# A two-layer decoder trunk in float32: the end of the kernel, the first load of weights, and the order of some weight splits

### Which function is being tuned?

```python
def _rmsnorm(x, g):
    y = x * lax.rsqrt(jnp.mean(x * x, axis=-1, keepdims=True) + EPS)
    return y * g
...
for l in range(DEPTH):
    xn = _rmsnorm(h, norm_mix[l])
    q_s, k_s, v_s, q_r, k_r, v_r, g_r = _project(xn, w_in[l], pos)
    o_swa = _swa_attend(...)        # softmax over a window of 128, with sinks and a bias
    o_ret, state = _retention(...)  # 4 heads, decay per head, rotary phase
    o_ret = o_ret * lax.rsqrt(mean(o_ret * o_ret) + EPS) * silu(g_r)
    h = h + concat([o_swa, o_ret]) @ w_o[l]
    a, b = split(_rmsnorm(h, norm_ffn[l]) @ w_gate_up[l])
    h = h + (silu(a) * b) @ w_down[l]
y = _rmsnorm(h, norm_final)
```

### What does the change do?

- **End.** In the last layer, the last pair of residual tiles is added tile by tile; ScalarE squares each tile, and TensorE sums those two squares over partitions itself, added to the sum that GpSimd made of the others. ScalarE multiplies the residual by the final gains as the tiles come, VectorE multiplies by the reciprocal root in four operations of 1152 columns instead of sixteen of 288 with both factors. The table of the root is loaded ahead of the last loop, the low parts that nobody reads are left out, as are two chunks that were loaded and split after the last round. GpSimd's loop over layers is written out.
- **Start.** The first piece of activations is loaded from ScalarE's queue behind the gains, and the weights are then first on theirs. All pairs of the first round take the same form: the high part from x times gain at once, and the low part from x, gain and high part.
- **Scores.** VectorE splits chunk 7 of a group's first round before the first scores instead of behind them; ScalarE splits one chunk more before the exponentials.
- **First silu.** Both engines split the last two chunks of the round before the first silu (ScalarE), or before the multiplication behind it (VectorE).

```diff
...
@@ -327,8 +326,6 @@
         @block.sync
         def _(sp):
-            load_x(sp, 0)
-
             def load_round(r, w, layer, n, kt0=0, sizes=FULL, chunks=4):
                 kt = kt0
                 for s in range(chunks):
@@ -359,7 +356,6 @@
                     for n, sizes in enumerate(DOWN_ROUNDS):
                         load_round(r0 + R_DOWN + i * 3 + n, w_down, layer, i, 16 * n, sizes)
-            load_round(DEPTH * ROUNDS, w_in, 0, 0, chunks=2)
         @block.scalar
@@ -411,6 +407,7 @@
             nc.scalar.preload_act_table(ACT.Square)
             act.dma_start(gains[:], gainsT).then_inc(gains_loaded, 16)
+            load_x(act, 0)
             load_x(act, 1)
             load_x(act, 2)
             act.dma_start(cst[:, 0:FIRST_COLS], tables[:, 0:FIRST_COLS]).then_inc(setup_consts, 16)
@@ -419,25 +416,13 @@
             act.dma_start(cst[:, FIRST_COLS:], tables[:, FIRST_COLS:]).then_inc(consts_loaded, 16)
             act.wait_ge(gains_loaded, 16)
-            def first_pair(j):
-
-                act.wait_ge(x_loaded[piece_of(j)], 16)
-                if j % 2 == 0:
-                    pair_hi(2 * j, 0)
-                    return
-                own = setup_xg[:, j - 1:j + 1, :]
-                for c in range(2):
-                    nc.scalar.activation(setup_xg[:, j - 1 + c, :], x_res[:, 2 * j + c, :], ACT.Copy,
-                                         scale=gains[:, 0, 2 * j + c:2 * j + c + 1])
-                act.drain()
-                nc.scalar.activation(xg_hi[:, 2 * j:2 * j + 2, :], own, ACT.Copy).then_inc(xg_hi_ready, 1)
-
             def first_squares(i):
                 part = slice(4 * i, 4 * i + 4)
                 nc.scalar.activation(setup_squares[:, part, :], x_res[:, part, :], ACT.Square).then_inc(sq_ready, 2)
             for j in range(8):
-                first_pair(j)
+                act.wait_ge(x_loaded[piece_of(j)], 16)
+                pair_hi(2 * j, 0)
                 split(0, j, j + 1)
             split(1, 0, 2)
             first_squares(0)
@@ -494,7 +479,7 @@
                             src.rearrange("p h (b t) -> p b h t", b=2), ACT.Copy)
                     ins.then_inc(q_staged, 1)
                     split(r, GLEAD, 8)
-                    split(r + 1, 0, 1)
+                    split(r + 1, 0, 2)
                     def exponentials(h):
@@ -516,7 +501,7 @@
                                              scale=s[:, 1:2]).then_inc(probs_ready, 1)
                     exponentials(0)
-                    split(r + 1, 1, 4)
+                    split(r + 1, 2, 4)
                     normalise(0)
                     exponentials(1)
                     split(r + 1, 4, 6)
@@ -641,9 +626,12 @@
                     if not first:
                         split_on(r)
                         split(r + 1, LEAD, 4)
+                    else:
+                        split(r + 1, GLEAD, 8)
                     act.wait_ge(ffn_gate, n + 1)
                     nc.scalar.activation(pair_tmp[:], pair_tmp[:], ACT.Silu).then_inc(ffn_silu, 1)
-                    split(r + 1, GLEAD if first else 4, 8)
+                    if not first:
+                        split(r + 1, 4, 8)
                     split(r + 2, 0, LEAD)
                     act.wait_ge(hid_ready32, n + 1)
                     steady(act)
@@ -656,20 +644,46 @@
                     gate_up(i + KT // 2, hid_hi[:, bass.ds(i * 2, 2), :])
                 split(r0 + R_DOWN, LEAD, LEAD + 1)
-                with act.Fori(0, 4) as i:
+                last = layer == DEPTH - 1
+
+                def down_pair(i, c, ends=False):
+                    r = r0 + R_DOWN + i * 6 + 3 * c
+                    t = i * 4 + 2 * c
+                    split(r, LEAD + 1, 8)
+                    split(r + 1, 0, 8)
+                    split(r + 2, 0, 8, DOWN_ROUNDS[2])
+                    if not ends:
+                        split(r + 3, 0, LEAD + 1)
+                    n = layer * 16 + 8 + i * 2 + c
+                    if ends:
+                        act.wait_ge(sq_added, n + 8 + 1)
+                        for k in range(2):
+                            act.wait_ge(x_new, n + 1 + k)
+                            nc.scalar.activation(pair_tmp[:, k, :], x_res[:, t + k, :],
+                                                 ACT.Square).then_inc(sq_ready, 1)
+                    else:
+                        act.wait_ge(x_new, n + 1)
+                        pair_squares(t, n + 8)
+                    if last:
+                        act.drain()
+                        for k in range(2):
+                            ins = nc.scalar.activation(x_res[:, bass.ds(t + k, 1), :], x_res[:, bass.ds(t + k, 1), :],
+                                                       ACT.Copy, scale=gains[:, 2 * DEPTH, bass.ds(t + k, 1)])
+                        ins.then_inc(xg_hi_ready, 1)
+                    else:
+                        pair_hi(t, layer * 2 + 2)
+
+                if last:
+                    nc.scalar.preload_act_table(ACT.Sqrt)
+                with act.Fori(0, 3 if last else 4) as i:
                     for c in range(2):
-                        r = r0 + R_DOWN + i * 6 + 3 * c
-                        split(r, LEAD + 1, 8)
-                        split(r + 1, 0, 8)
-                        split(r + 2, 0, 8, DOWN_ROUNDS[2])
-                        split(r + 3, 0, LEAD + 1)
-                        n = layer * 16 + 8 + i * 2 + c
-                        act.wait_ge(x_new, n + 1)
-                        pair_squares(i * 4 + 2 * c, n + 8)
-                        pair_hi(i * 4 + 2 * c, layer * 2 + 2)
+                        down_pair(i, c)
+                if last:
+                    down_pair(3, 0)
+                    down_pair(3, 1, ends=True)
             rms("rms_mix", DEPTH)
             for i in range(4):
-                act.wait_ge(y_ready, 4 * i + 4)
+                act.wait_ge(y_ready, i + 1)
                 act.dma_start(yT.rearrange("(t p) n -> p t n", p=P)[:, 4 * i:4 * i + 4, :],
                               x_res[:, 4 * i:4 * i + 4, :]).then_inc(out_stored, 16)
             act.wait_ge(out_stored, 64)
@@ -716,13 +730,7 @@
             nc.vector.memset(setup_hot[32:33, XLEN:XLEN + HEADS], 1.0).then_inc(setup_done, 1)
             dve.wait_ge(gains_loaded, 16)
             for j in range(8):
-                if j % 2 == 0:
-                    lo_of_pair(2 * j, 0, j)
-                else:
-                    dve.wait_ge(xg_hi_ready, j + 1)
-                    nc.vector.tensor_tensor(xg_lo[:, 2 * j:2 * j + 2, :], setup_xg[:, j - 1:j + 1, :],
-                                            xg_hi[:, 2 * j:2 * j + 2, :].bitcast(F32),
-                                            ALU.subtract).then_inc(xg_ready, 1)
+                lo_of_pair(2 * j, 0, j)
                 split(0, j, j + 1)
             def add_setup_squares(a, b, n):
@@ -824,9 +832,8 @@
                                                 cat_hi[:, bass.ds(g + 4 * h, 1), 0:NP].bitcast(F32),
                                                 ALU.subtract).then_inc(bank_read[BANK_OF[f"pv{h}"]], 1)
-                    split(r, GLEAD, 7)
+                    split(r, GLEAD, 8)
                     scores(0)
-                    split(r, 7, 8)
                     split(r + 1, 0, 2)
                     scores(1)
                     split(r + 1, 2, 3)
@@ -971,6 +978,12 @@
                                             cat_hi[:, bass.ds(g * 2 + HEADS, 2), :].bitcast(F32),
                                             ALU.subtract).then_inc(cat_ready, 1)
+                def add_last_to_residual(a, r, t):
+                    multiplied(dve, r)
+                    for k in range(2):
+                        nc.vector.tensor_tensor(x_res[:, t + k, :], acc[a][:, k, :], x_res[:, t + k, :], ALU.add)
+                        dve.drain().then_inc(x_new, 1)
+
                 def add_to_residual(a, r, i, c):
                     multiplied(dve, r)
                     xs = x_res[:, bass.ds(i * 4 + 2 * c, 2), :]
@@ -995,10 +1008,13 @@
                         split_on(r)
                     evacuate(pair_tmp[:], 0, r).then_inc(acc_read[0], 1)
                     dve.drain().then_inc(ffn_gate, 1)
-                    split(r + 1, GLEAD if first else 3, 6)
+                    split(r + 1, GLEAD if first else 3, 8 if first else 6)
                     dve.wait_ge(ffn_silu, n + 1)
                     nc.vector.tensor_tensor(pair_tmp[:], pair_tmp[:], over_pair(rstd[:]), ALU.mult)
-                    split(r + 1, 6, 8)
+                    if first:
+                        dve.drain()
+                    else:
+                        split(r + 1, 6, 8)
                     split(r + 2, 0, 3)
                     multiplied(dve, r + 1)
                     nc.vector.tensor_tensor(pair_tmp[:], acc[1], pair_tmp[:], ALU.mult).then_inc(acc_read[1], 1)
@@ -1013,22 +1029,36 @@
```

(52 more changed lines are left out.)

### What did one profiled run look like?

The page is one execution under the profiler, slowest core; times in us unless marked ns, Lnnn a source line. Parts: engine busy times, 40 slices in busy tenths (PEclk is TensorE's granted clock), DMA queues, the critical chain, the costliest instruction groups (busy, mean ns, idle before and its releaser), DMA issues.

```text
span 2617.2 us, 53415 instructions
## 1 busy us (share of the span) xinstructions
PE 2587.1 (99%) x19706; PEld 2558.3 (98%) x19706; DVE 1486.0 (57%) x2405; ACT 1251.2 (48%) x2227; POOL 160.8 (6%) x235
## 2 busy tenths in 40 slices
PE   8999999999999999999999999999999999999997
PEld 8999999999999999999999999999999999999997
DVE  6566665555555555555455666665555555554555
ACT  6455555444444444444444555554444444444443
POOL 2211102000000000000020110120000000000000
PEclk9999999999999999999999999999999999999998
DMA  7666655555555555555564666555555555555554
GB/s 243 203 203 202 201 180 182 169 167 164 165 166 163 166 159 168 167 166 161 165 215 149 203 206 196 188 181 168 165 165 164 160 168 164 165 161 163 165 168 141
DMA packets 131389, 458.97 MB, mean 175 GB/s; under 512 B 16357, under 2 KB 18685, under 8 KB 131328
## 3 DMA queue, kind: packets, MB, share of 16 engines
q1 hardware_dynamic: 113328, 404.05, 49.8%
q0 software_dynamic: 14880, 48.39, 6.0%
q10 hardware_dynamic: 3120, 5.71, 0.6%
HBM read 436.18 MB, written 27.54 MB: 177 GB/s over the span
## 4 chain that ended last, share of the span: by engine, by line
PE 64%; issue 32%; DVE 2%; ACT 1%; POOLq 1%; DVEq 0%; DMA 0%; ACTq 0%; SPq 0%
PE ps L1052 20%; PE ps L1054 20%; PE ps L1056 20%; PE ps L1218 1%; PE ps L1277 1%; PE ps L1286 1%; DVE rot_tmp L959 0%; PE ps L1239 0%; DVE w_lo L685 0%; PE ps L1268 0%; POOLq L1361 0%; POOLq L1363 0%; DVE x_res L1030 0%; DVE rstd L705 0%; ACT w_hi L373 0%
## 5 line engine op out<-in xcount | busy, mean ns | idle before, releaser
L685 DVE TENSOR_TENSOR w_lo<-raw,w_hi 128x512 fp32r<-128x512 f32 x1572 | 1057.3, 679 | 874.7 <-ACT w_hi L373 855.2
L373 ACT ACTIVATE w_hi<-raw 128x512 fp32r<-128x512 f32 x1572 | 965.2, 621 | 1106.6 <-PE ps L1056 1101.4
L1052 PE MATMUL ps<-xg_hi,w_hi 128*128 128x288 f32 x4224 | 1264.3, 299 | 12.7 <-DVE w_lo L685 12.4
L1056 PE MATMUL ps<-xg_hi,w_lo 128*128 128x288 f32 x4224 | 1247.3, 295 | 0.0
L1054 PE MATMUL ps<-xg_lo,w_hi 128*128 128x288 f32 x4224 | 1245.4, 295 | 0.0
L1052 PEld LDWEIGHTS ps<-xg_hi,w_hi 128*128 128x128 f32 x4224 | 794.7, 188 | 21.4 <-issue 10.7
L1054 PEld LDWEIGHTS ps<-xg_lo,w_hi 128*128 128x128 f32 x4224 | 793.9, 188 | 0.6
L1056 PEld LDWEIGHTS ps<-xg_hi,w_lo 128*128 128x128 f32 x4224 | 794.3, 188 | 0.0
L1054 PE MATMUL ps<-cat_lo,w_hi 128*128 128x288 f32 x1024 | 303.4, 296 | 0.0
L1056 PE MATMUL ps<-cat_hi,w_lo 128*128 128x288 f32 x1024 | 302.2, 295 | 0.0
L1052 PE MATMUL ps<-cat_hi,w_hi 128*128 128x288 f32 x1024 | 300.8, 294 | 0.0
(11 more groups left out here) (200 smaller groups left out, 1188.4 us busy)
## 6 DMA issues: line engine op xcount, KB each, us to landing
raw<-w_gate_up SPq DMA_DIRECT2D x352, 512.0 KB, 3.6
raw<-w_in SPq DMA_DIRECT2D x178, 512.0 KB, 3.7
raw<-w_down SPq DMA_DIRECT2D x160, 512.0 KB, 3.6
raw<-w_o SPq DMA_DIRECT2D x64, 512.0 KB, 4.0
st<-state POOLq DMA_DIRECT2D x16, 1024.0 KB, 10.1
new_rs<-st POOLq DMA_DIRECT2D x16, 1024.0 KB, 7.5
raw<-w_down SPq DMA_DIRECT2D x32, 256.0 KB, 2.6
yT<-x_res ACTq DMA_DIRECT2D x4, 576.0 KB, 3.1
```

The source lines that it names most:

```text
L373: nc.scalar.activation(w_hi[q][:, 0:n, :], raw[s][:, n * (j % 2):n * (j % 2) + n, :], ACT.Copy).then_inc(hi_ready[q], 1)
L685: nc.vector.tensor_tensor(w_lo[q][:, 0:n, :], raw[s][:, n * (j % 2):n * (j % 2) + n, :], w_hi[q][:, 0:n, :].bitcast(F32), ALU.subtract).th ...
L1052: nc.tensor.matmul(out, w_hi[q][:, t, cols], x_hi[:, x, :], start=(k == 0), stop=False, skip_group_check=True)
L1056: ins = nc.tensor.matmul(out, w_lo[q][:, t, cols], x_hi[:, x, :], start=False, stop=(k == kts - 1), skip_group_check=True)
```

### How long did it take before?

| | us |
|---|---|
| median of three runs | 2620.09 |
| the profiled execution, its own time | 2618.75 |
| its span | 2617.2 |
| TensorE busy | 2587.1 (99%) |
| VectorE busy | 1486.0 (57%) |
| ScalarE busy | 1251.2 (48%) |
| GpSimd busy | 160.8 (6%) |
| mean DMA rate | 175 GB/s |

### What did the forecast say?

The prediction took TensorE to bound the kernel almost throughout, with weight traffic and other engines hidden. From 2620.1 us it subtracted 4.2 (end), 2.4 (gaps) and 0.5 (start) to reach 2613.0 us, range 2610.0 to 2616.2.

### Faster or slower?

About level: a run takes 0.22% less time than it did.

The changed kernel takes 2614.65 us (median of ten runs, 2614.12 to 2615.40) against 2620.28 us (median of ten, 2619.51 to 2621.95): ratio 0.9978, 95% interval 0.9969 to 0.9987. That lies inside the forecast range, 1.65 us above the forecast 2613.0.

A forecast was written before the change was run, and what follows sets the result against it.

The forecast's parts named there:

- the gaps: TensorE's waits at each layer's first-group scores (0.36 us) and first silu (0.72 us) go, gaining 2.4 us in all.
- the start: First round: weights issued about 0.8 us sooner, first activations behind the gains, later ones sharing bandwidth; gain 0.5 us.
- The end: After the last product: sum over partitions done 2.6 us sooner, then wider output operations; 4.2 us gained together.
- the forecast that the stores would nearly be the limit: At the output, store issues spread over 5.5 us would nearly limit once wide products take about 5.3 us.
- The forecast's 5.3 us for the four wide multiplications: At the output, four wide products replace sixteen operations of 6.96 us; worked out from the add's 0.75 us for 576 columns.
- the forecast's slower case: Scores' delay reaching TensorE in all 8 groups (5.6 us) and activations 3 us later: about 2621.6 us; slower given 0.03.
- The rival, later scores in every group: Scores start one split later in all 8 groups, delaying TensorE 0.7 us each, 5.6 us in all; slower given 0.03.

### Why was the prediction right in its sum and wrong at the start?

The kernel became 5.6 us faster by the medians (2620.28 to 2614.65 us); forecast were 7.1 us. The gain has two causes, and each was measured by itself, against 2620.54 us: the reworked end alone took 2617.52 us, and the splits of weights into high and low part moved ahead of the scores and of the first silu, alone, took 2617.25 us. The main reason that it fell short is that the first load of activations moved to ScalarE's queue: it costs 1.67 us (2614.65 us with the move, 2612.98 us without).

That the sum came as near as 1.65 us is in part luck. In the two traces the gaps gave 1.6 us more than was forecast, the start 2.6 us less, and TensorE's slower pace in the down projections, which no term had, took 2.4 us.

- **The end, forecast 4.2 us: right in size, 4.0 us in the traces.** The stretch from the last product to the end of the span went from 18.7 to 14.7 us. Its halves were sized wrongly against each other. Up to the reciprocal 3.1 us were saved (6.16 to 3.05 us), where 2.6 were forecast. Behind it only 0.9 us were saved, though VectorE's output operations fell from 6.96 to 5.16 us: the four stores then follow each other without a gap at 327 to 394 GB/s, the longest takes 4.0 us from issue to landing instead of 3.1, and the forecast that the stores would nearly be the limit came out as the limit itself. The forecast's 5.3 us for the four wide multiplications was near the 5.16 us measured, but does not follow from the one row it names: twice 0.75 us for each would be 6.0 us.
- **The gaps of TensorE at the first group's scores and behind the first silu of each layer, forecast 2.4 us: the gaps named are the ones that went, but the term was mis-sized.** By the times at which VectorE reads TensorE's sums, 4.0 us went in the two traces: 0.61 and 0.93 us in the first groups of the two layers, 0.98 and 0.98 us at the first silus, and 0.2 and 0.35 us over the other three groups of each layer. The waits printed in the rows, 0.36 and 0.72 us, are too small as the price of a gap, as these rows of before show:

```profile
486.61 0.30 PE L1054 MATMUL ps<-xg_lo,w_hi 128*128 128x288 f32 x1
486.75 0.29 PE L1056 MATMUL ps<-xg_hi,w_lo 128*128 128x288 f32 x1
487.76 0.40 PE L1052 MATMUL ps<-xg_hi,w_hi 128*128 128x288 f32 x1 [0.72 <-DVE w_lo L685]
488.00 0.29 PE L1054 MATMUL ps<-xg_lo,w_hi 128*128 128x288 f32 x1
```

  In the stream a product starts 0.13 us behind the one before. Over the gap the starts are 1.01 and then 0.24 us apart, so the stream loses 0.88 + 0.11 = 0.99 us, not 0.72. The wait is counted from the modelled end of an overlapped matmul.
- **The start, forecast a gain of 0.5 us: wrong in sign; this step failed.** With the whole start of before put back the changed kernel took 2613.50 us, so the start cost 1.15 us where 0.5 us of gain were forecast. The forecast set the earlier issue of the weights against activations that share the bandwidth, took the fifth chunk for the one that waits for them, and counted on a small gain. In fact moving the first piece of activations to ScalarE's queue put 288 KB ahead of all the other pieces. Both queues were in use and the DMA engines were full (412 GB/s between 10 and 17 us), so the third piece was there at 13.43 us instead of 10.22. TensorE waited 2.21 us for the third chunk and 0.63 us for the fifth, and VectorE's first read-out of a query came at 55.64 us, against 53.55 to 54.52 us in four traces with the start of before. The 3 us by which the forecast's slower case let the activations come late did happen, with 3.2 us. The earlier weights gained nothing either: the first product was at 8.96 us, within the 8.22 to 10.03 us of those four traces. A kernel with the first piece as second on the weights' queue had its first product at 9.73 us and yet took only 2613.51 us, with its third piece there at 11.08. That the activations share the bandwidth with the weights was seen; which queue's later loads pay for it was not. The DMA page of the Trainium skill ("DMA: Bandwidth & Descriptors", "Queues, rings and completion order") says that each DMA engine goes round between the queues that have work, packet by packet. The trace agrees in that both queues are served side by side: between 5 and 8 us of before, 0.61 MB moved on ScalarE's queue and 0.52 MB on SyncE's, at 396 GB/s in all.
- **The low parts of the activations made in one form for all pairs, for which nothing was counted:** it gives 0.5 us (2613.50 us with the old form and load, 2612.98 us with the new form and old load).
- **The rival, later scores in every group: it did not happen.** The groups of a layer behind its first became 0.05 to 0.13 us shorter each, and the moved splits alone gained 3.3 us.
- **What no step had:** in the down projection the same stream of products ran at 132.2 ns each in the trace of before and 132.8 ns in the changed kernel, 1.2 us in each layer. What chooses between the two is open. It fits that the traces differ by 3.6 us and the medians by 5.6: the profiled execution of before (2618.75 us) had the quick pace in both layers, and the ten timed runs beside it lie 0.8 to 3.2 us above it. Besides, the profiled execution of the changed kernel lay 0.7 us above its own median. The pace of the timed runs was not recorded, so this is not proved.

### What carries over to other kernels?

When two DMA queues are full together, the order within each decides what is late: count the bytes ahead of every load that the first stage needs, not only ahead of the first one, and judge a start by when its last chunk is done rather than by when TensorE begins. Price a gap in a stream of overlapped matmuls by the starts on both sides of it; here that gave 0.99 us where the wait read 0.72. Before trusting a difference of two traces below a tenth of a per cent, see where each profiled execution lies among its timed runs. Four traces with one and the same start had their first product between 8.22 and 10.03 us and ended the first round within 0.6 us of each other.

### What did the runs show of the hardware?

- One stream of 128x288 float32r products, the same program with no wait in it, settles at 132.2 or 132.8 ns per product for a whole loop of some 280 us, and can take either in the two layers of one execution. This was seen in the down projection alone: the output projection of the attention took 12.69 to 12.70 us for 96 products, 132.2 ns each, in both layers of all eight traces. The Trainium skill ("TensorE: Matmul & The Clock Gate", "Back-to-back issue gap") has N/2.4 + 2.5 ns for an isolated gap at the full clock, by which an estimate for 288 columns is 122.5 ns. Each product here also loads weights, and both measured cadences lie above it.
- The last sum over partitions ran at the lower of the two levels before (granted 0.50, that is 1.2 GHz), after 4.25 us without a matmul, and its two records took 1.33 us; in the changed kernel the sum of GpSimd's part ran directly behind the products, two records in 0.65 us, and the four records of the last two squares took 1.27 us. The columns are the window and its length, the busy time of TensorE, its weight loads, VectorE, ScalarE and GpSimd with the number of records, the granted clock as a share of 2.4 GHz, the DMA share and GB/s; before and after:

```profile
2602.70:2604.20 1.50, 1.33 (x2) 0.50 (x2) 0.71 (x2) 0.38 (x2) 0.00 (x0) 0.50 0.02 5
```

```profile
2598.90:2601.40 2.50, 1.78 (x7) 0.65 (x5) 0.92 (x2) 1.70 (x4) 0.00 (x0) 1.00 0.00 0
```

  In the changed kernel TensorE stood for only 0.63 us ahead of the last squares and kept the full clock (2.4 GHz), so the shorter chain also saved part of the sum itself.
- At the start the granted clock of the rows does not tell how fast the products follow each other. In the trace of before it reads 1.00 between 8.2 and 12.2 us, while products start 0.24 us apart (9.07, 9.31, 9.55, 9.79 us); spacings of 0.13 us begin at 13.98 us. In the eight traces they begin between 11.88 and 16.22 us, whatever the start, which is one more reason to judge a start by medians.
